# Mixture-of-experts block: which expert pairs are summed by products, and the order of the last additions

**Profile.** How to read it: one execution, slowest core, us unless ns; L and a number is a source line. 1 busy time by engine, 2 the same in 40 slices (tenths; PEclk the granted TensorE clock), 3 DMA queues, 4 the chain that set the end, 5 groups by cost and what they waited for, 6 DMA issues and landing times.

```text
span 512.7 us, 6580 instructions
## 1 busy us (share of the span) xinstructions
PE 449.1 (88%) x2272; PEld 282.0 (55%) x2272; DVE 237.8 (46%) x617; ACT 143.8 (28%) x244; POOL 81.7 (16%) x82
## 2 busy tenths in 40 slices
PE   4899999999999699996889999999999999787811
PEld 3688888888888588883343334333433433233310
DVE  3827837347845844127243346235435632011386
ACT  3655426253262531545011110111111110011115
POOL 1404435012500300011221100110110010100000
PEclk9999999999999899996989999999999999899966
DMA  8632498621222129945799999999999999996624
GB/s 311 187 104 82 129 362 265 192 81 63 69 76 82 41 103 404 394 196 216 276 379 409 418 418 417 417 420 419 420 420 419 419 419 421 416 419 284 245 88 164
DMA packets 33978, 141.80 MB, mean 277 GB/s; under 512 B 5873, under 2 KB 6145, under 8 KB 22176
## 3 DMA queue, kind: packets, MB, share of 16 engines
q1 hardware_dynamic: 28800, 132.13, 65.4%
q0 software_dynamic: 4720, 9.14, 5.2%
q10 hardware_dynamic: 432, 0.19, 0.2%
HBM read 134.04 MB, written 14.68 MB: 290 GB/s over the span
## 4 chain that ended last, share of the span: by engine, by line
PE 74%; DMA 10%; DVE 6%; SPq 5%; issue 2%; ACT 1%; DVEq 0%; POOLq 0%; ACTq 0%
PE ps_bank L1726 17%; PE ps_bank L1675 11%; PE ps_bank L1677 11%; PE ps_bank L1676 11%; PE ps_bank L1756 8%; DMA sb_wgu<-in_w_expert_up 5%; PE ps_bank L1739 3%; PE ps_bank L1559 3%; PE ps_bank L1719 3%; SPq L640 2%; DMA sb_y_in<-y_rows 2%; PE ps_bank L1570 2%; PE ps_bank L1641 2%; DVE sb_orow L1250 1%; SPq L637 1%
## 5 line engine op out<-in xcount | busy, mean ns | idle before, releaser
L1726 PE MATMUL ps_bank<-sb_wgu,sb_xsT 128*64 128x512 f32 x512 | 119.4, 604 | 9.8 <-DMA sb_wgu<-in_w_expert_up 8.9
L1726 PEld LDWEIGHTS ps_bank<-sb_wgu,sb_xsT 128*64 128x64 f32 x512 | 37.4, 138 | 74.1 <-issue 73.8
L1675 PE MATMUL ps_bank<-sb_w_hi,sb_hT_hi 128*128 128x512 f32 x176 | 71.6, 407 | 2.2 <-DVE sb_w_lo L1085 2.2
L1677 PE MATMUL ps_bank<-sb_w_hi,sb_hT_lo 128*128 128x512 f32 x176 | 69.5, 395 | 0.0
L1676 PE MATMUL ps_bank<-sb_w_lo,sb_hT_hi 128*128 128x512 f32 x176 | 69.4, 394 | 0.0
L1756 PE MATMUL ps_bank<-sb_wd,sb_actT 128*64 128x512 f32 x256 | 58.8, 599 | 9.0 <-DVE sb_actT L1430 5.1
L1085 DVE SCALAR_TENSOR_TENSOR sb_w_lo<-sb_w_raw,sb_gmix,sb_w_hi 128x512 fp32r<-128x512 f32 x44 | 38.2, 886 | 50.8 <-ACT sb_w_hi L783 50.7
L1424 DVE TENSOR_TENSOR sb_acts<-sb_silu_g,ps_bank 128x256 f32<-128x256 f32 x16 | 6.7, 421 | 113.8 <-ACT sb_silu_g L896 113.8
L783 ACT ACTIVATE sb_w_hi<-sb_w_raw,sb_gmix 128x512 fp32r<-128x512 f32 x44 | 31.4, 721 | 64.4 <-PE ps_bank L1677 38.5
L896 ACT ACTIVATE sb_silu_g<-ps_bank 128x256 f32<-128x256 f32 x16 | 6.2, 384 | 138.5 <-PE ps_bank L1726 138.5
L1020 POOL DMA_INDIRECT sb_xs<-hx_rows,sb_row_of x16 | 16.2, 1015 | 157.7 <-DVE sb_row_of L1360 139.3
(11 more groups left out here) (196 smaller groups left out, 585.2 us busy)
## 6 DMA issues: line engine op xcount, KB each, us to landing
sb_wd<-in_w_expert_down SPq DMA_DIRECT2D x32, 1024.0 KB, 21.6
sb_wgu<-in_w_expert_gate_up SPq DMA_DIRECT2D x30, 1024.0 KB, 18.0
sb_wgu<-in_w_expert_up SPq DMA_DIRECT2D x30, 1024.0 KB, 20.6
sb_w_raw<-in_w_in SPq DMA_DIRECT2D x44, 256.0 KB, 3.3
y_rows<-sb_wide SPq DMA_DIRECT2D x16, 256.0 KB, 4.1
sb_w_raw<-in_w_out SPq DMA_DIRECT2D x16, 256.0 KB, 2.8
sb_y_in<-y_rows SPq DMA_DIRECT2D x8, 512.0 KB, 7.5
sb_x<-in_x SPq DMA_DIRECT2D x4, 512.0 KB, 6.1
```

The costliest lines, as they stand in the source:

```text
L1675: pe.matmul(dst, high[:, k, tokens(t)], w_hi_of(g), start=first, stop=False)
L1677: ins = pe.matmul(dst, low[:, k, tokens(t)], w_hi_of(g), start=False, stop=last)
L1726: ins = pe.matmul(gate_up_bank[half, :], xsT[:, k, half], wgu[slot][:, :, k, :], start=(k == 0), stop=(k == ND - 1))
```

**Old kernel.**

| What | Before |
|---|---|
| Median time | 515.45 us |
| The profiled execution's own time | 514.5 us |
| Its span | 512.7 us |
| TensorE matmul, busy | 449.1 us (88%) |
| VectorE, busy | 237.8 us (46%) |
| ScalarE, busy | 143.8 us (28%) |
| GpSimd, busy | 81.7 us (16%) |
| Weights' queue (q1), share of 16 transfer engines | 65.4%, 132.13 MB |
| Indirect queue (q0, also small loads), the same | 5.2%, 9.14 MB, 4720 packets |

**Task.**

```python
x = x + jnp.concatenate([ret, sgu], axis=-1) @ w_out[l]
x = x + hierarchical_moe(rmsnorm(x, norm_ffn_gain[l]), ...)   # 32 experts, top 2
return rmsnorm(x, final_norm_gain)

# hierarchical_moe, for each expert e of a group, gates being zero for all but two
a = t @ w_gate_up[e]; b = t @ w_up[e]
act = silu(a) * b * gates[:, e]
y = y + act @ w_down[e]
```

**Change tried.** Pairs 3, 6 and 9 are scattered to HBM as the others are; only pair 15 is summed by products (`SUMMED` = 1, `SENT` = 15). Its gate and up weights are loaded in halves of four of the eight row blocks, each half with a semaphore of its own, and its matmuls wait for the halves one after the other. At the end the tiles are finished one by one. For tiles 0 and 1 VectorE adds pair 15's banks and then the rows read back. For tiles 2 and 3 TensorE adds the rows read back into pair 15's banks, by products with the identity, and VectorE adds the banks. ScalarE sums the squares of a whole row. The branch for crowded experts (not taken with this input) stands behind the final stores.

```diff
-SUMMED = NGROUP - 1
+SUMMED = 1
 SENT = NPAIR - SUMMED
+BACK = 2
 ...
         def by_sums(r, q):
-            if isinstance(r, int):
-                return r == NGROUP - 1 and q == LAST - 1
-            return q == 0
+            return isinstance(r, int) and GP * r + q >= SENT
 ...
 # SyncE
-            group(NGROUP - 1, LAST - GP)
+            sp.wait_ge(s_gu, NPAIR - GP)
+            for half in range(2):
+                for i in range(2):
+                    for m, w in ((0, w_gate), (1, w_up)):
+                        sp.dma_start(wgu[i][:, m, half_rows(half)], w[NE - 2 + i][:, half_rows(half)]
+                                     ).then_inc(s_wlast[half], 16)
+            sp.wait_ge(s_down, 2 * (NPAIR - GP))
+            for i in range(2):
+                down(i, NE - 2 + i, s_wd[0])
 ...
-            sp.wait_ge(s_down, 2 * NPAIR)
+            for t in range(NT):
+                sp.wait_ge(s_out, t + 1)
+                sp.dma_start(out[0, tokens(t), :], outrow[:, t, :]).then_inc(s_stored, 16)
+            sp.wait_ge(s_stored, 16 * NT)
             with if_crowded(sp):
 ...
 # ScalarE
+            act.activation(root_again[:], eps, ACT.Sqrt)
+            for t in range(NT):
+                if t < BACK:
+                    act.wait_ge(s_back, TOPK * t + TOPK)
+                else:
+                    act.wait_ge(s_added, SUMS * (SUMMED - 1) + 2 * t + 2)
+                sum_squares(t, 2, xs[0][:])
+                act.wait_ge(s_ss, NT + t + 1)
+                deviation(2, slice(t, t + 1), stat[:, 6, t:t + 1], eps)
             with if_crowded(act):
 ...
-            for t in range(NT):
-                act.wait_ge(s_added, SUMS * (SUMMED - 1) + t + 1)
-                half_squares(t, 0, 1)
 ...
 # VectorE
-            add_back(0)
-            add_back(1)
-            dve.wait_ge(s_back, TOPK * NT)
-            add_pair(NGROUP - 1, LAST - 1, banks=last_sum_bank)
+            add_last(0)
+            add_last(1)
+            add_back(0)
+            add_back(1)
+            finished(0)
+            add_last(2)
+            finished(1)
+            add_last(3)
+            finished(2)
+            finished(3)
             with if_crowded(dve):
 ...
+            def add_back(t):
+                dve.wait_ge(s_yin[t], 16 * TOPK)
+                dve.wait_ge(s_added, 2 * t + 2)
+                for pick in range(TOPK):
+                    if pick:
+                        dve.wait_ge(s_back, TOPK * t + pick)
+                    dve.tensor_tensor(x[:, t, :], y_in[:, pick, t, :], x[:, t, :], ALU.add
+                                      ).then_inc(s_back, 1)
+            def add_last(t):
+                for c in range(2):
+                    dve.wait_ge(s_sum, SUMS * (SUMMED - 1) + 2 * t + c + 1)
+                    add(2 * t + c, s_added, last_sum_bank, True)
+            def finished(t):
+                rstd(2, slice(t, t + 1), 1 + NT + t + 1).then_inc(s_rstd2, 1)
+                dve.wait_ge(s_rstd2, t + 1)
+                dve.scalar_tensor_tensor(outrow[:, t, :], x[:, t, :], rstd_of(2, t), gain_row[:],
+                                         ALU.mult, ALU.mult).then_inc(s_out, 1)
 ...
 # TensorE, token_sums
+                back = by_tile and t >= BACK
                 for y in (y_hi, y_lo):
-                    ins = pe.matmul(banks[i % len(banks)][:, :], spread_to[0:width, tokens(t)],
+                    ins = pe.matmul(dst, spread_to[0:width, tokens(t)],
                                     y[0:width, c * R:(c + 1) * R], start=(y is y_hi),
-                                    stop=(y is y_lo))
+                                    stop=(y is y_lo and not back))
+                if back:
+                    pe.wait_ge(s_yin[t], 16 * TOPK)
+                    for pick in range(TOPK):
+                        ins = pe.matmul(dst, ident, y_in[:, pick, t, c * R:(c + 1) * R],
+                                        start=False, stop=(pick == TOPK - 1))
 # TensorE, pair_gate_up
+                last = isinstance(r, int) and GP * r + q == NPAIR - 1
+                if last:
+                    pe.wait_ge(s_wlast[0], 64)
+                else:
+                    at_least(pe, s_wgu[q % GP], r, 64, 64 * (q // GP + 1))
                 def between(k):
+                    if last and k == 3:
+                        pe.wait_ge(s_wlast[1], 64)
```

More of the change, by code:

```diff
@@ L58 @@
 SUMS = 2 * NT
-EARLY_SUMS = 6
 VALUES = 6
+BACK = 2
 KEEP_BUSY = (8, 6, 12)
@@ L436, in build @@
         g_prep = sem("general_preparation_steps")
+        g_ss = sem("general_squares_summed")
+        g_sd = sem("general_deviation_made")
+        g_rstd = sem("general_final_scale_made")
+        g_out = sem("general_rows_finished")
+        g_stored = sem("general_output_stored")
+        s_wlast = [sem(f"last_weights_loaded{half}") for half in range(2)]
         s_half = sem("first_gate_up_half_done")
@@ L536, in by_sums @@
         def by_sums(r, q):
-            if isinstance(r, int):
-                return r == NGROUP - 1 and q == LAST - 1
-            return q == 0
[L543 to L547, removed]
+            return isinstance(r, int) and GP * r + q >= SENT
         def sums_before(r, q):
-            if isinstance(r, int):
-                return 0, 0 if r == 0 else NGROUP - 2
-            return 1, -1 if q == 0 else 0
+            return max(GP * r + q - SENT, 0) if isinstance(r, int) else 0
         def sent_before(r, q):
-            if isinstance(r, int):
-                return 0, q if r == 0 else GP + 2 * (NGROUP - 2) + q
-            return 2, 1 + max(q - 1, 0)
+            return (0, min(GP * r + q, SENT)) if isinstance(r, int) else (GP, q)
         def after(eng, sem, r, per_pair, pairs, add=0):
             mul, const = pairs
-            if not isinstance(r, int) and per_pair * (mul + const) + add == 0:
-                return
             at_least(eng, sem, r, per_pair * mul, per_pair * const + add)
@@ L571, in wait_down_read @@
             after(eng, s_y, r, 2, sent_before(r, q))
-            after(eng, s_ylo, r, 2, sums_before(r, q))
+            if sums_before(r, q):
+                eng.wait_ge(s_ylo, 2 * sums_before(r, q))
         def comes(r, q):
@@ L741, in _ @@
                     down(0, e, g_w)
-            for t in range(NT):
-                sp.wait_ge(s_out, t + 1)
-                sp.dma_start(out[0, tokens(t), :], outrow[:, t, :]).then_inc(s_stored, 16)
-            sp.wait_ge(s_stored, 16 * NT)
+                for t in range(NT):
+                    sp.wait_ge(g_out, t + 1)
+                    sp.dma_start(out[0, tokens(t), :], outrow[:, t, :]).then_inc(g_stored, 16)
+                sp.wait_ge(g_stored, 16 * NT)
         @block.scalar
@@ L918, in group @@
                     after(act, s_sent, r, 16, sent_before(r, q))
-                    after(act, s_sum, r, SUMS, sums_before(r, q))
+                    if sums_before(r, q):
+                        act.wait_ge(s_sum, SUMS * sums_before(r, q))
                     if by_sums(r, q):
@@ L936, in _ @@
                 act.wait_ge(g_added, SUMS * NE * NWIN)
-            for t in range(NT):
-                act.wait_ge(s_added, SUMS * (SUMMED - 1) + t + 1)
-                half_squares(t, 0, 1)
[L943 to L949, removed]
+                for t in range(NT):
+                    if t:
+                        act.wait_ge(g_ss, t)
+                    act.activation(xs[0][:], x[:, t, :], ACT.Square, accum_out=stat[:, 6, t:t + 1]
+                                   ).then_inc(g_ss, 1)
+                act.wait_ge(g_ss, NT)
+                act.activation(stat[:, 7], stat[:, 6], ACT.Sqrt, scale=1.0 / D, bias=eps
+                               ).then_inc(g_sd, 1)
         @block.gpsimd
@@ L1442, in gated_low, with gate_pair, add @@
                                          ALU.mult, ALU.subtract).then_inc(sem, 1)
-            def gate_pair(r, q):
-                after(dve, s_sum, r, SUMS, sums_before(r, q))
+            def gate_pair(n):
+                if n:
+                    dve.wait_ge(s_sum, SUMS * n)
                 spreading(P, s_spread)
                 for c in range(2):
-                    after(dve, s_yhi, r, 2, sums_before(r, q), c + 1)
+                    dve.wait_ge(s_yhi, 2 * n + c + 1)
                     gated_low(c, P, s_ylo)
-            def add(i, sem, banks=sum_bank):
+            def add(i, sem, banks=sum_bank, by_tile=False):
@@ L1454, in add @@
                 c, t = divmod(i, NT)
+                if by_tile:
+                    t, c = divmod(i, 2)
                 to = x[:, t, c * R:(c + 1) * R]
                 dve.tensor_tensor(to, banks[i % len(banks)][:, :], to, ALU.add).then_inc(sem, 1)
[L1458 to L1466, removed]
+            def add_back(t):
+                dve.wait_ge(s_yin[t], 16 * TOPK)
+                dve.wait_ge(s_added, 2 * t + 2)
+                for pick in range(TOPK):
@@ L1467, in add_back @@
                     if pick:
```

(65 more changed lines are left out.)

**Estimate beforehand.** The prediction took the weight stream to bound the expert loop and VectorE alone to make the tail. Scatters +2.5, branch +1 and tail -9 gave about -5.5 us, so 510.0 us, range 506.0 to 515.0.

**Outcome.** Change in run time: -0.47%.

The changed kernel takes 514.04 us (median of 22 runs, 510.8 to 517.9); the kernel before, run beside it, 516.48 us (22 runs, 514.7 to 520.4). The ratio is 0.9953, with a 95% interval of 0.9935 to 0.9970: 2.4 us faster, between 1.5 and 3.4. The forecast was 5.5 us.

A forecast was written before the change was run, and what follows sets the result against it.

The forecast's parts named there:

- The expert loop is bound by the weight stream, and products taken off TensorE free no time: Expert loop: transfer engines full at about 420 GB/s from 300 to 420 us; taking 48 products off TensorE saves nothing.
- The three scatters cost 2.5 us: Expert loop: scatters replacing products for pairs 3, 6 and 9 join the full stream, adding 2.5 us carried to the tail.
- The tail: 18 us from the last rows read back to the last finished row become 8 to 10, and the branch costs 1: After the last landing: last row finished in 8 to 10 us instead of 18; branch behind last store adds about 1.
- The path to the end runs over pair 14's scatter and the rows read back: End of kernel: the path runs from pair 14's weights over its scatter to the rows read back; no separate size.
- The halved loads have slack: Last pair's gate and up weights: halved loads shorten only that pair's own chain, which has slack; no time counted.
- the way to slower that the prediction named: Tail: TensorE idles before read-back rows, clock low; eight products cost 8 us more, about 517.5 us; slower overall given 0.13.

**Why the prediction held in direction and missed in size.**

The forecast was 5.5 us faster; measured were 2.4 us (1.5 to 3.4). The main cause of the small gain: scattering pairs 3, 6 and 9 to HBM in place of summing them by products costs 3.9 us (2.5 to 5.3), measured on the kernel before with that part alone, and so takes back more than half of the 6.7 us (4.7 to 8.7) that the new tail and the halved loads bring, measured with the products put back. With the three scatters issued but moving no rows the kernel gained 6.9 us (ratio 0.9867), so it is the rows moved that cost. Pair 14's weights also land later with them: at 459.0 to 462.1 us in the traces of five kernels that move these rows (461.1 in the mean), at 456.0, 457.9 and 459.4 us in the three that don't (457.8).

Against the forecast, 3.1 us are missing. By the middle values 1.4 of them are the scatters (3.9 instead of 2.5) and 1.3 the tail with the branch (6.7 instead of 8); 0.4 remain over. Each of the two intervals reaches its forecast, so the split is an estimate.

- *The expert loop is bound by the weight stream, and products taken off TensorE free no time.* This held. The kernel with the products (0.9871) and the one with neither products nor rows moved (0.9867) are equally fast, and the kernel before with the scatters alone did less on TensorE and was slower. In the changed kernel TensorE waits 18.9 us for gate and up weights from 250 us on, where it waited 8.9 us before: the work taken away turned into waiting.
- *The three scatters cost 2.5 us.* This step failed, by size. The forecast took the indirect queue's mean share of the 16 transfer engines and divided it by its transfers, at most 0.95 us each; its 2.5 us for three lies even under the 2.9 us of this ceiling. Measured: 1.3 us each (3.9 / 3), and 1.4 by the difference between the changed kernel and the one with the products put back (4.2 / 3). The interval of the 3.9 us begins at 2.5, but the second difference (4.2 us) and the one to the kernel that moves no rows (4.4 us) lie above the forecast too, so that the term was too small is likely, not certain. The three scatters' 0.80 MB at the stream's 420 GB/s are 1.9 us, and the queue's share from 256 to 456 us rises by as much (9.3% against 8.4% with no rows moved, 0.9% of 200 us is 1.8). The rest, some 2 us, is not in the mean. The transfer engines finish unevenly: in the changed kernel their share doesn't drop at once at the last weights but declines in steps from 471 to 476 us. The Trainium skill says on its page "DMA: Bandwidth & Descriptors" (section "Why a DMA increments its semaphore by 16 and not by 1") that the engines of one transfer finish independently, and that only the full count means that all data landed; the stepped decline agrees with it. That the scatters worsen the unevenness was not isolated, so where the 2 us come from stays open.
- *The tail: 18 us from the last rows read back to the last finished row become 8 to 10, and the branch costs 1.* Together this was -8 us; it measured -6.7 with an interval that holds 8. The kernel that moves no rows shows the step at full clock: 9.8 us from the landing of tile 3's rows (492.7 us) to the last row, the upper end of the forecast. With the products put back it is 11.5 us (493.8 to 505.3): the first two identity products took 3.23 us instead of 1.98, after TensorE had waited 2.9 us before them, and the granted clock was 0.58 from 491.3 to 495.2 us. So the way to slower that the prediction named, a low clock in the read-back products, came in part, at some 1.7 us (11.5 against 9.8) instead of 8. (Its sum for that case is a little off as well: 510.0 and 8 make 518, not 517.5.) The branch measured 1.2 us in the traces and 1.0 by the ratios, as forecast, though the two intervals overlap.
- *The path to the end runs over pair 14's scatter and the rows read back.* In the changed kernel's trace it didn't: pair 14 was so late that its chain went on over the last pair on TensorE (gate and up, down, sums), and VectorE started on the last banks only at 490.5 us. With the last pair's weights loaded whole, and with the throwaway products, it was the same. Where the weights came earlier, with the products back, with no rows moved, or in the execution without the branch at the end, it ran over the rows read back, as forecast.
- *The halved loads have slack.* Loaded whole, the kernel's ratio was 0.9934 against 0.9953, no difference that can be told. In the trace the last pair then did wait, for 2.83 us.

A reading that fell: the two traces alone blame TensorE's clock for 2.8 us, since pair 14's gate and up matmuls took 9.90 us instead of 7.09. With throwaway products before them they took 7.09 us again and the time was no better (ratio 0.9991), though these products ended 1.2 us after the weights had landed and so cost something themselves. With no rows moved the matmuls took 8.47 us and the gain was there; with only the branch at the end left out they took 7.09 us and the time was 1.0 us less, about what the branch itself shows in the traces (1.2 us); and the kernel before had such a slow pair too, number 13 at 8.75 us. Each of the eight traces has one such pair among the last three, and which it is decides little.

**What to carry to other kernels.**

Where the transfer engines are full, don't price an added transfer by its bytes or its queue's mean share alone: here rows worth 1.9 us of the stream cost 3.9. Work on an engine that waits anyway (here TensorE's products) was the cheaper way to bring the rows home, even if it looks like the larger work. And measure the parts of a mixed change alone: here one part brought 6.7 us, the other cost 3.9, and the kernel with only the first was the better one (510.63 us).

**What the runs showed of the hardware.**

- A scatter whose places are all out of bounds still makes its packets (5152 in the page, as with rows), but costs nothing that can be measured: ratio 0.9867, against 0.9871 for the kernel that sums these three pairs by products and doesn't issue the scatters.
- TensorE's gate and up matmuls of one pair took 7.09 us at a granted clock of 1.00 and 8.5 to 9.9 us where the clock fell to the lower of its two levels, half, for a part of them (0.50 from 460 to 465 us in the changed kernel). Ahead of the slow ones TensorE had mostly waited 3.1 to 3.5 us for weights, once 2.83 us; yet one pair ran at full speed after a wait of 3.54 us, with the last pair loaded whole.
- One kernel's executions spread over 6 to 7 us here (514.7 to 520.4 us for the one before, 510.8 to 517.9 us for the changed one), and the landing of the same pair's weights in single traces over some 3 us (459.0 to 462.1 us in five kernels that all scatter 15 pairs). A difference of two single traces under that size names suspects, not causes.
